# Two output products moved into the last attention head, weight splits dealt anew, one output store issued by ScalarE

**Trace summary.** How to read it: one execution, slowest core, us unless ns; L and a number is a source line. 1 busy time by engine, 2 the same in 40 slices (tenths; PEclk the granted TensorE clock), 3 DMA queues, 4 the chain that set the end, 5 groups by cost and what they waited for, 6 DMA issues and landing times.

```text
span 577.1 us, 9116 instructions; the slowest of 8 cores (576.0 to 577.1 us)
## 1 busy us (share of the span) xinstructions
PE 565.8 (98%) x3322; PEld 508.4 (88%) x3322; DVE 392.5 (68%) x758; ACT 338.1 (59%) x724; POOL 167.0 (29%) x220
## 2 busy tenths in 40 slices
PE   8999999999999999999999999999999999999994
PEld 6878899988898898998998988988887899999883
DVE  4888877155665755766656657557687598488986
ACT  5767667345564744635546647445684357699762
POOL 0002354221355331437212453311210000035630
PEclk9999999999999999999999999999999999999999
DMA  8959642000210200301101103007209497255002
GB/s 220 296 154 239 153 141 77 9 24 15 79 30 12 58 8 1 87 11 32 27 9 59 28 12 36 2 1 208 84 7 264 147 282 219 78 151 159 18 2 73
DMA packets 21418, 50.65 MB, mean 88 GB/s; under 512 B 2399, under 2 KB 8127, under 8 KB 21183
## 3 DMA queue, kind: packets, MB, share of 16 engines
q1 hardware_dynamic: 21231, 49.91, 31.7%
q10 hardware_dynamic: 144, 0.16, 0.1%
HBM read 45.87 MB, written 4.19 MB: 87 GB/s over the span
## 4 chain that ended last, share of the span: by engine, by line
PE 91%; DVE 4%; ACT 2%; DMA 1%; issue 1%; SPq 0%; DVEq 0%; ACTq 0%
PE bank L77 20%; PE bank L79 19%; PE bank L78 19%; PE bank L725 7%; PE bank L715 4%; PE bank L716 4%; PE bank L713 4%; PE bank L712 4%; PE bank L714 4%; DMA x_raw<-in_x_t 1%; PE bank L608 1%; PE bank L609 1%; PE bank L869 1%; DVE w_lo L1283 1%; PE bank L852 1%
## 5 line engine op out<-in xcount | busy, mean ns | idle before, releaser
L489 POOL TENSOR_SCALAR prob<-prob,rinv 128x512 f32<-128x512 f32 x88 | 56.9, 666 | 141.9 <-DVE rinv L1465 141.6
L1283 DVE TENSOR_TENSOR pt_lo<-bank,pt_hi 128x384 fp32r<-128x384 f32 (+1 forms) x120 | 64.9, 546 | 23.4 <-ACT pt_hi L922 20.9
L922 ACT ACTIVATE pt_hi<-bank 128x384 fp32r<-128x384 f32 (+1 forms) x120 | 57.4, 486 | 39.4 <-PE bank L725 38.6
L1449 DVE TENSOR_REDUCE mx<-bank 128x1 f32<-128x512 f32 x96 | 61.6, 653 | 26.3 <-PE bank L716 26.0
L1106 ACT ACTIVATE prob<-bank,nmax 128x512 f32<-128x512 f32 x88 | 57.8, 660 | 33.9 <-DVE nmax L1456 33.7
L725 PE MATMUL bank<-ident,prob 128*128 128x128 f32 x329 | 55.7, 273 | 0.4 <-DVE pt_lo L1283 0.3
L77 PE MATMUL bank<-pt_hi,v_hi 128*128 128x384 f32 (+1 forms) x120 | 48.9, 407 | 0.1
L725 PEld LDWEIGHTS bank<-ident,prob 128*128 128x128 f32 x329 | 41.0, 139 | 7.3 <-issue 2.9
L1283 DVE TENSOR_TENSOR w_lo<-w_raw,w_hi 128x1024 fp32r<-128x1024 f32 (+1 forms) x37 | 39.6, 1100 | 7.3 <-ACT w_hi L922 6.9
L922 ACT ACTIVATE k_hi<-bank 128x512 fp32r<-128x512 f32 x32 | 19.2, 602 | 39.9 <-PE bank L79 39.0
L79 PE MATMUL bank<-pt_hi,v_lo 128*128 128x384 f32 (+1 forms) x120 | 40.2, 335 | 0.0
(11 more groups left out here) (237 smaller groups left out, 1658.9 us busy)
## 6 DMA issues: line engine op xcount, KB each, us to landing
w_raw<-in_w_ring SPq DMA_DIRECT2D x32, 512.0 KB, 5.3
x_raw<-in_x_t SPq DMA_DIRECT2D x32, 256.0 KB, 7.6
own_raw<-in_w_own SPq DMA_DIRECT2D x11, 512.0 KB, 4.3
bias_line<-line_sb SPq DMA_DIRECT2D x5, 576.0 KB
u_raw<-in_w_u SPq DMA_DIRECT2D x8, 320.0 KB, 3.7
bias<-bias_line SPq DMA_DIRECT2D x8, 256.0 KB, 3.6
up_raw<-in_w_up SPq DMA_DIRECT2D x4, 448.0 KB, 4.4
x_own<-in_x_rows SPq DMA_DIRECT2D x3, 512.0 KB, 11.4
```

The source lines that it names most:

```text
L922: copy = lambda out_, in_: nc.scalar.activation(out_, in_, ACT.Copy)
L1283: return tt(dst, src, r(hi), ALU.subtract)
L1449: nc.vector.reduce_max(mx[:, block_no(h, i) % 2, kb:kb + 1], bank[kb][:, 0:width(i, kb)], AX.X).then_inc(max_done, 1)
```

**Timings so far.**

| what | value |
|---|---|
| median of 3 runs | 597.5 us (578.16, 597.5, 597.52) |
| the profiled execution | 579.05 us |
| its span, slowest core | 577.1 us (all cores 576.0 to 577.1) |
| mean granted TensorE clock, core 3 | 0.998 |
| TensorE busy | 565.8 us, 98% |
| VectorE busy | 392.5 us, 68% |
| ScalarE busy | 338.1 us, 59% |
| share of TensorE in the chain that ended last | 91% |

**Computes.**

```python
def layer_a(x):                      # 8 heads, latent keys and values, chunk-causal
    c_q, c_kv, k_rope, gate = split(x @ w_in_a)
    o = attention(rms_norm(c_q) @ w_uq, rms_norm(c_kv) @ w_ukv, rope(k_rope))
    return layer_norm(ALPHA * x + (o * silu(gate)) @ w_o_a)

k, v = split(layer_a(x) @ w_kv_shared)
def layer_b(x):                      # 16 heads, window of 128, sinks, relative bias
    q, gate = split(x @ w_in_b)
    return layer_norm(ALPHA * x + (windowed(q, k, v) * silu(gate)) @ w_o_b)
out = layer_b(layer_a(x))            # everything float32
```

**Patch.** In the first layer the products of the output for k = 0 and 1, both halves n, are made at four places within the steps of the last two heads; before, only k = 0 was, at two places. Gated head 0 is split earlier, weight 3 within the last head's turn, and the rest in another order. In the second layer the low parts of weights 29 and 31 are split in halves and at other places, and a table of ScalarE is loaded at another place. The last quarter of the output is stored by a transfer that ScalarE's queue issues instead of SyncE's.

```diff
@@ -287,11 +287,12 @@
         eng.wait_ge(w_split, m + 1)
 
 
-    HIGH_FILL = [(), ("w", 1, 0), ("w", 1, 1), ("g", 0), ("w", 2, 0), ("w", 2, 1), ("g", 1), ("g", 2), (), ("g", 3), ("g", 4), (),
-                 ("g", 5)]
-    LOW_FILL = [(), (), (), ("w", 1, 0), ("w", 1, 1), ("g", 0), ("w", 2, 0), ("w", 2, 1), ("g", 1), ("g", 2), (), ("g", 3),
-                ("g", 4), (), ("g", 5)]
-    EARLY = 3
+    HIGH_FILL = [(), ("w", 1, 0), ("w", 1, 1), ("w", 2, 0), ("w", 2, 1), ("g", 1), ("g", 2), (), ("g", 3), ("w", 3, 0), ("w", 3, 1),
+                 ("g", 4), ("g", 5)]
+    LOW_FILL = [(), (), (), ("w", 1, 0), ("w", 1, 1), ("w", 2, 0), ("w", 2, 1), ("g", 1), ("g", 2), (), ("g", 3), ("w", 3, 0),
+                (), ("w", 3, 1), ("g", 4), ("g", 5)]
+    OUT_FILL = {("PV", HA - 2, KBS - 3): (0, 0), ("T", HA - 1, 3): (0, 1),
+                ("PV", HA - 1, KBS - 3): (1, 0), ("PV", HA - 1, KBS - 1): (1, 1)}
     LATE = range(PAIRS - 3, PAIRS)
 
     tile_bank = lambda n: bank[(2, 3, 6, 7)[n] if n < 4 else 2 + n % 2]
@@ -434,7 +435,7 @@
                 load_w(m)
                 for n in BIAS_BEHIND.get(m, ()):
                     load_bias(n)
-            for part, (t, n) in enumerate(((0, 0), (0, 1), (1, 0), (1, 1))):
+            for part, (t, n) in enumerate(((0, 0), (0, 1), (1, 0))):
                 sp.wait_ge(row_done, BLOCKS + part + 1)
                 cols = slice(n * CH, (n + 1) * CH)
                 sp.dma_start(out[t * P:(t + 1) * P, cols], y_rows[:, 1 + t, cols]).then_inc(out_stored, 16)
@@ -648,11 +649,12 @@
                                w_hi[slot(k)][:, cols], w_lo[slot(k)][:, cols], k == 0, k == KD - 1)
 
             for st in STEPS:
-                if st in (("PV", HA - 1, KBS - 3), ("PV", HA - 1, KBS - 1)):
-                    pe.wait_ge(exp_done, last_exp)
-                    w_ready(pe, 0)
-                    pe.wait_ge(g_split, 1)
-                    output_a(0, 0, int(st[2] == KBS - 1))
+                if st in OUT_FILL:
+                    k, n = OUT_FILL[st]
+                    pe.wait_ge(exp_done, score_no(HA - 1, BLOCKS - 1, n) + 1)
+                    w_ready(pe, k)
+                    pe.wait_ge(g_split, k + 1)
+                    output_a(0, k, n)
                 if st[0] == "QN" or st[0] == "QR":
                     out_ = claim(st)
                     if st == ("QR", 0):
@@ -763,7 +765,7 @@
             rows = lambda t: slice(t * P, (t + 1) * P)
             for seq, t in enumerate(ORDER):
                 need(pe, half_added, 2 * (seq - 1))
-                for k in range(int(seq == 0), KD):
+                for k in range(2 if seq == 0 else 0, KD):
                     w_ready(pe, k)
                     if seq == 0:
                         pe.wait_ge(g_split, k + 1)
@@ -1070,7 +1072,7 @@
 
             def gated_head_high(h):
                 act.wait_ge(gated_done, h + 1)
-                act.wait_ge(score_done, last_exp)
+                act.wait_ge(score_done, last_exp if h > 0 else score_no(HA - 2, BLOCKS - 1, NCH - 1) + 1)
                 copy(g_hi[:, h, :], gate[:, h, :]).then_inc(g_hi_done, 1)
 
 
@@ -1114,13 +1116,17 @@
                         w_high_half(*of)
                     else:
                         gated_head_high(*of)
+                if st == ("E", HA - 1, 1, NCH - 1):
+                    gated_head_high(0)
                 if st == ("E", 0, 1, NCH - 1):
                     act.wait_ge(line_made, 1)
                     nc.scalar.activation(line_sb[:, :], ps_of(0)[0:HB, 0:LINE], ACT.Copy, scale=-1.0).then_inc(line_copied, 1)
-            for h in range(HA - 2, HA):
-                gated_head_high(h)
-            for m in range(EARLY, KD):
-                w_high(m)
+            gated_head_high(HA - 2)
+            w_high(4)
+            w_high(5)
+            gated_head_high(HA - 1)
+            w_high(6)
+            w_high(7)
 
             def root(row):
                 act.wait_ge(mean_done, row + 1)
@@ -1249,6 +1255,8 @@
                     swa_turn_high(n - 4)
                 if n >= 5:
                     values_low(n - 5)
+                if n == PAIRS + 2:
+                    nc.scalar.preload_act_table_set("sqrt_and_others")
                 if n - 5 in LATE:
                     gated_high(n - 5)
                 if 1 <= n <= PAIRS:
@@ -1257,8 +1265,6 @@
                     swa_softmax(n - 2)
                 for m in TURNS.get(n, ()):
                     w_high(m)
-                if n == PAIRS + 2:
-                    nc.scalar.preload_act_table_set("sqrt_and_others")
             values_low(PAIRS - 1)
             gated_high(PAIRS - 1)
 
@@ -1274,6 +1280,8 @@
 
             for r in range(2):
                 root_b(r)
+            act.wait_ge(row_done, BLOCKS + 4)
+            act.dma_start(out[P:, CH:], y_rows[:, 2, CH:]).then_inc(out_stored, 16)
 
         @block.vector
         def _(dve):
@@ -1469,16 +1477,20 @@
                     tt(gate[:, h, :], ps_of(h)[:, 0:NQ], gate[:, h, :], ALU.mult).then_inc(gated_done, 1)
                 if st in (("V", 3, 6), ("V", 3, 7)):
                     w_low_half(0, st[2] - 6)
+                if st == ("S", HA - 1, BLOCKS - 1, 1):
+                    gated_head_low(0)
                 if st[0] == "PV" and st[1] == HA - 1 and st[2] < len(LOW_FILL) and LOW_FILL[st[2]]:
                     what, *of = LOW_FILL[st[2]]
                     if what == "w":
                         w_low_half(*of)
                     else:
                         gated_head_low(*of)
-            for h in range(HA - 2, HA):
-                gated_head_low(h)
-            for m in range(EARLY, KD):
-                w_low(m)
+            w_low(4)
+            w_low(5)
+            gated_head_low(HA - 2)
+            w_low(6)
+            gated_head_low(HA - 1)
+            w_low(7)
 
 
             def add_half(row, t, x, bank0, n):
@@ -1599,8 +1611,8 @@
                 low(gb_lo[:, n, :], gate_b[:, n, :], gb_hi[:, n, :]).then_inc(gb_split, 1)
 
 
-            LOWS = {1: (24,), 3: (25,), PAIRS + 1: (28,), PAIRS + 2: (29, 30, 31)}
-            HALVES = {5: (26, 0), 6: (26, 1), 7: (27, 0), 8: (27, 1)}
+            LOWS = {1: (24,), 3: (25,), PAIRS + 1: (28,), PAIRS + 2: (30,)}
+            HALVES = {5: (26, 0), 6: (26, 1), 7: (27, 0), 8: (27, 1), PAIRS + 2: (29, 1)}
             for n in range(PAIRS + 4):
                 if 2 <= n < PAIRS + 2:
                     swa_minima(n - 2)
@@ -1609,10 +1621,16 @@
                 if 4 <= n < PAIRS + 4:
                     for b in range(2):
                         swa_turn_low(n - 4, b)
+                if n == PAIRS + 3:
+                    w_low_half(31, 0)
                 if n == PAIRS:
                     query_low(n - 1)
                 if n >= 5:
                     gating(n - 5)
+                if n == PAIRS + 2:
+                    w_low_half(29, 0)
+                if n == PAIRS + 3:
+                    w_low_half(31, 1)
                 if 2 <= n < PAIRS + 2:
                     for a in range(2):
                         swa_inverse(n - 2, a)
@@ -1620,10 +1638,10 @@
                     query_low(n - 1)
                 if n - 5 in LATE:
                     gated_low(n - 5)
+                if n in HALVES:
+                    w_low_half(*HALVES[n])
                 for m in LOWS.get(n, ()):
                     w_low(m)
-                if n in HALVES:
-                    w_low_half(*HALVES[n])
             gating(PAIRS - 1)
             gated_low(PAIRS - 1)
             dve.wait_ge(affine_b_in, 32)
```

**Outcome.** The kernel needs nearly the same time, 0.41% less.

The kernel after takes 585.8 us in the median of 10 runs (575.62 to 595.92), the kernel before 597.53 us (578.07 to 597.96). In 7 of the 10 runs before and in 5 of the 10 after, some cores were granted less of TensorE's clock and took about 20 us longer, so the ratio is taken over the other runs alone. It is 0.9959, with a 95% interval of 0.9943 to 0.9974: a gain of 2.4 us (1.5 to 3.3) of 578.

What follows compares the result with a forecast made beforehand. The prediction took TensorE to bound the kernel, so only its idle time or the tail could shrink: 0.7 + 0.3 + 0.4 = 1.4 us, from 597.5 to 596.1 us, with a range of 575.6 to 597.8 us.

Steps and rivals of the forecast that it cites:

- What bounds the kernel: Both changed places: TensorE bounds them, 91% of the chain, 98% busy; only its idle time or the tail can shrink.
- The list of waits holds all that matters: TensorE's idle time: little of it, and the three listed waits of 0.7, 0.4 and 0.3 us are all that matters.
- 0.7 us, 0.4 us, 0.3 us: TensorE waits for low halves: first-layer output weight 0.7 us, turned probability 0.4 us, one in the last head 0.3 us.
- How the wait for weight 3 was closed: First layer: weight 3 split in the last head's turn and two more products before that turn's end remove 0.7 us.
- Splits and table load in the second layer: Before the turned probabilities' copies: dealing out VectorE's 3.49 us of splits and loading ScalarE's 1.28 us table earlier frees 0.4 us.
- The store: Last output quarter: the other store gives nothing, since the last issue, at 574.1 us, did not queue behind the third.
- The slower side: Last head: extra split delays turned probabilities' low halves, TensorE waits 0.6 us at several, 599 us; slower by over 2%: 0.02.
- The scale of the forecast: Whole kernel: 1.4 us taken from the median of 597.5 us gives 596.1 us, 0.2% less; range 575.6 to 597.8 us.

**Why the prediction had the direction and the kind right, and the size too small.**

**The main cause.** The change closes pauses of TensorE, which bounds the kernel; none of its products is saved. Around the last head, from the last score product to the first product of the second layer, the time falls from 56.47 to 54.37 us in the mean of the cores with a granted clock of 0.995 or more, 2.1 us. With the first layer's part of the change alone (early products and the new order of splits) the kernel took 0.9961 of the time before (0.9942 to 0.9979), nearly the 0.9959 of the whole change. The second layer gives 0.7 us more (100.78 to 100.08 us), and the store nothing that can be seen. The forecast was 1.4 us; the traces show 2.8 us, the times 2.4 us (1.5 to 3.3).

**What bounds the kernel: right.** The forecast was that only idle time of TensorE or the tail could be won. Waits for a weight's low part (0.7 us), the last turned probabilities (0.4 us) and a low part in the last head (0.3 us) were named, and all three are gone from TensorE's list of waits.

**"The list of waits holds all that matters": the step that failed.** It was taken as complete. A third of the gain around the last head comes from two pauses that it does not show. The forecast put them at nothing. Their 0.7 us and what the three listed waits really cost (0.9, 0.7 and 0.4 us, see below) make 2.7 us where it had 1.4. At the end of the head before the last, products with the values started 0.46 and 0.36 us behind the matmul before them, where 0.17 us is the pace. These are the rows of core 4 before:

```profile
415.87 0.56 DVE L1283 TENSOR_TENSOR pt_lo<-bank,pt_hi 128x384 fp32r<-128x384 f32 x1 [0.49 <-ACT pt_hi L922]
416.81 0.42 DVE L1283 TENSOR_TENSOR pt_lo<-bank,pt_hi 128x256 fp32r<-128x256 f32 x1
```

```profile
416.02 0.33 PE L79 MATMUL bank<-pt_hi,v_lo 128*128 128x384 f32 x1
416.48 0.44 PE L77 MATMUL bank<-pt_hi,v_hi 128*128 128x384 f32 x1
416.76 0.33 PE L78 MATMUL bank<-pt_lo,v_hi 128*128 128x384 f32 x1
416.93 0.34 PE L79 MATMUL bank<-pt_hi,v_lo 128*128 128x384 f32 x1
417.29 0.39 PE L77 MATMUL bank<-pt_hi,v_hi 128*128 128x256 f32 x1
417.52 0.28 PE L78 MATMUL bank<-pt_lo,v_hi 128*128 128x256 f32 x1
417.64 0.28 PE L79 MATMUL bank<-pt_hi,v_lo 128*128 128x256 f32 x1
```

TensorE goes on 0.05 and 0.06 us behind the end of VectorE's low parts (416.43 and 417.23 us), so it waits for these. From 416.02 to 417.64 us it is 1.62 us. After the change the same piece takes 1.63 us with three more matmuls of 0.23 us in it, so 0.7 us was hidden there. By the durations only 0.13 + 0.02 us of it is idle. When this one product was made later instead, with all else kept, the stretch around the last head took 0.7 us more (55.03 to 55.11 us).

**"0.7 us, 0.4 us, 0.3 us": terms that were too small.** The idle time that the profile lists begins where the last matmul's modelled end is. But in a full stream the next matmul starts before that end. The wait for weight 3 on core 4 before:

```profile
435.96 0.39 PE L79 MATMUL bank<-w_hi,gated_lo 128*128 128x512 f32 x1
437.00 0.50 PE L77 MATMUL bank<-w_hi,gated_hi 128*128 128x512 f32 x1 [0.65 <-DVE w_lo L1283]
437.34 0.40 PE L78 MATMUL bank<-w_lo,gated_hi 128*128 128x512 f32 x1
```

The first two starts are 1.04 us apart instead of 0.23 us, and the next one follows after 0.34 instead of 0.23 us: 0.81 + 0.11 = 0.92 us lost where 0.65 us is listed. The wait for the turned probabilities, listed with 0.41 us on this core, cost 0.68 us by the same reckoning (starts 0.80 and 0.34 us apart), and 0.7 us is what the second layer gave with its part of the change alone. The wait in the last head, listed with 0.25 us, cost 0.49 us and costs 0.08 us after. The Trainium skill, TensorE: Matmul & The Clock Gate, section "Step-by-step: what each phase is for", says that the drain of one matmul overlaps the fill of the next, so a stream pays for its columns only while a lone matmul pays more. The trace agrees: 0.23 us from start to start in the stream, 0.39 us for the matmul.

**How the wait for weight 3 was closed: right on the split, wrong on the early products.** The forecast gave two reasons: its split moves into the last head's turn, and two more output products stand before the end of that turn. With the split put behind that head again, and all else kept, the stretch took 0.7 us more, and TensorE waited 0.4 us. The early products cannot cover this wait. They close pauses ahead of it, so TensorE comes to it earlier: the last matmul ahead of the wait starts 24.91 us behind the last score product before, and 23.79 us behind it in that run. The wait was shorter there only because the low half came earlier still, at 24.57 us instead of 25.95 us. What had held it back before is the order of splits, core 4:

```profile
434.21 0.53 ACT L922 ACTIVATE gated_hi<-gate 128x384 fp32r<-128x384 f32 x1 [2.65 <-DVE gate L1469]
434.64 4.83 ACT L922 ACTIVATE w_hi<-w_raw 128x1024 fp32r<-128x1024 f32 x5
```

```profile
435.71 4.63 DVE L1283 TENSOR_TENSOR w_lo<-w_raw,w_hi 128x1024 fp32r<-128x1024 f32 x4 [0.39 <-ACT w_hi L922]
```

ScalarE waited 2.65 us for the last gated head with weight 3 behind it, and VectorE then waited 0.39 us for ScalarE. In the new order weights 4 and 5 stand ahead of the last gated head. The forecast did not count this.

Of the 2.1 us, then, 0.7 us hang on the first early product and 0.7 us on weight 3's split within the head, each shown by a run of its own. The starts on core 4 give 0.4 us more for the wait in the last head, which the second early product now fills, and, net, 0.2 to 0.3 us for the new order (0.92 us lost at weight 3 before, 0.66 us with its split put back, where the starts are 0.78 and 0.34 us apart). These two are read from the traces and were not run alone. The last 0.1 us is spread.

**Splits and table load in the second layer: right, with a term that was too small.** The forecast had both as obstacles before the last turned probabilities. On core 4 before they end together:

```profile
553.43 3.49 DVE L1283 TENSOR_TENSOR w_lo<-w_raw,w_hi 128x1024 fp32r<-128x1024 f32 x3
...
556.26 1.09 ACT L922 ACTIVATE ptb_hi<-bank 128x512 fp32r<-128x512 f32 x2
...
556.89 1.29 DVE L1283 TENSOR_TENSOR ptb_lo<-bank,ptb_hi 128x512 fp32r<-128x512 f32 x2
```

ScalarE's copies start behind its table load, and VectorE, busy with splits until then, takes up the low parts at 556.89 us without idle time. With the new splits but the table load put back, those copies start 88.7 us behind the first product of the second layer, as before, and TensorE loses the same 0.7 us. So dealing out the splits does not close this wait by itself. The second layer took 101.4 us in that run, against 100.8 us before and 100.1 us after, because about 0.5 us were lost at a second wait, for the low part of a gated head, behind a half split that the new order puts ahead of it. Whether the earlier table load alone would have given the whole 0.7 us was not tried. The Trainium skill, ScalarE: Activation LUTs, section "What ACT_TABLE_LOAD costs", gives about 1283 ns for the load, which the trace confirms with 1.28 us, and about 1380 ns more for a drain, of which this stretch shows nothing: the next copy starts 1.30 us behind the start of the load.

**The store: right.** With the last quarter stored by SyncE again, the last issue stays 5.1 us behind the last output product, and the end 2.5 to 2.7 us behind the issue, within what the change shows. No ratio of times stands behind this, only the trace.

**The slower side did not come.** The fear was that VectorE, said to work through the last head without a pause, would bring low parts of the turned probabilities late. It is not quite without a pause: on core 4 it was idle for 0.34 us twice early in that head. The extra split of weight 3 delayed nothing that TensorE needed: the same sequence of matmuls in that head, from 419.83 to 431.84 us before and from 419.57 to 431.58 us after, takes 12.01 us both times.

**The scale of the forecast.** It took 1.4 us off a median of 597.5 us, to 596.1 us. The median measured is 585.8 us. Of the 11.7 us between the medians the change made about 2.4 us; the rest comes from the clock that the cores were granted. That 585.8 us lies in the range of 575.6 to 597.8 us is owed to the width of the range, which says little about a gain of 1.4 or 2.8 us.

**What to carry to other kernels.**

Where TensorE is 98% busy, read what it loses from start to start: a matmul's start minus the start before it, minus the pace of that form, and add the slower first step behind it. In this kernel that found pauses that the list of waits does not show, and it sized those that are listed. Then put work that needs nothing new, here the first products of the next stage, into the places where a chain of dependent copies runs out of independent matmuls. When two engines hold up the same copy until the same moment, as the splits and the table load did here, moving one of them may give nothing: dealing out the splits did not close that wait while the load stayed. And look at what stands ahead in the order of each engine: a split that is ready to be made can stand behind one that is not. A table load belongs where ScalarE waits for another engine anyway; in front of copies that TensorE needed it cost 1.3 us here.

**What was not expected of the hardware.**

At three waits between 128x512 matmuls a pause of TensorE cost 0.27 us more than its listed idle time (0.65, 0.41 and 0.39 us listed, 0.92, 0.68 and 0.66 us lost): 0.16 us because the matmul before it no longer overlaps the next (0.39 us long, 0.23 us apart in the stream), and 0.11 us because the second matmul behind the pause starts 0.34 us after the first.

In the profiled execution after, the cores with a mean granted clock of 0.946 were about 20 us later at the last score product (430.50 to 431.14 us against 410.31 to 411.42 us), and from there to the end they lost nothing: 54.36 to 54.39 us and 100.08 to 100.10 us for the two stretches, as on the other cores. On core 0 the granted clock was 0.81 to 0.92 in the first 200 us and 1.00 from there on. In the run with the store put back alone, core 4 was at 1.00 from 300 us to the last score product, then at 0.90 and at 0.81, and the two stretches took 58.5 and 112.0 us. So a profile with a low mean clock can be read in the stretches where its cores had the full clock, once the clock of each stretch has been looked up.
